# Recurrent gates as two row tiles, with the weight casts behind the gate curves on ScalarE

## The chip, the cores and the metric

One core of a Trainium2 chip runs the whole program. The metric is the device time of one launch in microseconds (us), taken as the median of several runs. TensorE multiplies; ScalarE, VectorE and GpSimd prepare its operands and empty its accumulators (PSUM); SyncE issues the loads.

## The reference

Two blocks follow one another on a 1024 x 1024 activation. The change lies in the first block's gated linear recurrence:

```
h = rms_norm(x, norm1_g);  z = h @ w_in;  lru_x, lru_gate, ... = split(z)
lru_x = causal_dwconv(lru_x, lru_conv_w) + lru_conv_b           # width 4
xh = lru_x.reshape(b, s, 16 heads, 64)
r = sigmoid(einsum('bshi,hij->bshj', xh, wa) + ba)              # 64 x 64 per head
i = sigmoid(einsum('bshi,hij->bshj', xh, wx) + bx)
log_a = -8 * r * softplus(-lam);  a = exp(log_a)
b = sqrt(-expm1(2 * log_a)) * (i * lru_x)
h_t = a_t * h_(t-1) + b_t                                       # scan over positions
y_lru = h * gelu(lru_gate)
```

Then come a gated short convolution, an output projection, a feed-forward part with convolution, and a second block with latent attention, pooling and layer norm. None of these is touched.

## The kernel before

Channels lie on the 128 partitions and the 1024 positions on the free axis. Each f32 matrix product is made of three products of split operands: `hi` is the operand cast to the matmul's type (fp32r), `lo` is the rest, and `matmul3` adds hi x hi, hi x lo and lo x hi, each as two matmuls of 512 columns. Every engine has a hand-written program of its own, and semaphores tie them together, so an engine's order of work is the order of its code.

The recurrence has 1024 channels in eight tiles of 128, each with two heads of 64. For tile c TensorE computes two projections of 48 matmuls: block `N_LRU` (the recurrence's input) into ps[0] and block `N_LRU + 1` (its gate) into ps[1]. Between them stand the gate products (`gates`) of the tile before: 12 matmuls into ps[2] (r) and ps[3] (i), with a 128 x 128 weight that holds two heads' 64 x 64 blocks on its diagonal and zeros beside them.

The weights of each block pass through two sets of buffers, even blocks through set 0 and odd ones through set 1: SyncE loads `w_raw`, ScalarE casts it to `w_hi` (`high`), GpSimd subtracts to give `w_lo` (`low`), and TensorE's `project` waits for `w_lo`. `high(N_LRU + 2, c)` prepares the next tile's first projection and can start once the current tile's first projection has released set 0. `high(N_LRU + 3, c)` does so for the second projection, in set 1.

ScalarE also makes the convolution's first tap (`conv_first`), the gate curves (two tanh of ps[2] and ps[3], then tanh, exp and square root with two table loads), the cast `xc_hi` of the convolved tile, and the gelu. VectorE does three further taps (`convolve`), the algebra and scan of the recurrence (`recur`), and the low halves for the gate products (`second_parts`). In PE's loop tile c is projected while ScalarE and VectorE work on tile c-1:

```
with act.Fori(1, LRU_TILES - 1) as c:
    conv_first(c, bass.ds(c, 1))          # its last statement: high(N_LRU + 2, c)
    gate_curves(c - 1, bass.ds(c - 1, 1))
    gate_weights(c, bass.ds(c, 1))
    gate_gelu(c, bass.ds(c, 1))           # high(N_LRU + 3, c), xc_hi, gelu
```

After the eight tiles TensorE has the last tile's gate products and twelve projections of the short convolution (`N_SC` onward), of which the first four write ps[0] to ps[3].

Of the kernel before, what the change touches and what calls it, by code (L numbers as in the profile page):

```python
# [16 lines left out]
P = 128  # L17
# [146 lines left out]
def program(nc, x, norm1_g, w_in, lru_conv_w, lru_conv_b, lru_wa, lru_ba, lru_wx, lru_bx, lru_lambda,  # L164
# [6 lines left out]
    with ctx:  # L171
# [26 lines left out]
        bd_raw = at("bd_raw", G0 + 8 * TILE, [2, LRU_TILES, P])  # L198
        bd_hi = at("bd_hi", G0 + 10 * TILE, [2, P], f32r)
        bd_lo = at("bd_lo", G0 + 11 * TILE, [2, P], f32r)  # L200
# [3 lines left out]
        gelu_gate = tile("gelu_gate", G0, 15)  # L204
        gelu_last = tile("gelu_last", G0, 8)
# [111 lines left out]
        half_bx = const("half_bx", 8)  # L317
# [20 lines left out]
        def sem(name):  # L338
            return ctx.enter_context(nc.semaphore(name))
# [21 lines left out]
        IDENT, BD_ZEROED, SMALL_CONST, ALL_CONST = 1, 2, 7, 23  # L361
# [12 lines left out]
        conv_base, conv_done, xc_hi_done, xc_lo_done = (sem("conv_base"), sem("conv_done"),  # L374
            sem("xc_hi_done"), sem("xc_lo_done"))
        bd_hi_done, ri_done, rt_done, it_done = (sem("bd_hi_done"), sem("ri_done"), sem("rt_done"),
            sem("it_done"))
        gelu_done, ex_done, s_done, root_s, y_done = (sem("gelu_done"), sem("ex_done"),
# [220 lines left out]
        def _(sp):  # L599
# [48 lines left out]
            sp.wait_ge(const_done, BD_ZEROED)  # L648
            for which, wg in enumerate((lru_wa, lru_wx)):
                heads = wg.rearrange("o (c e) i j -> (o e) i c j", e=2)  # L650
                for e in range(2):
                    sp.dma_start(bd_raw[64 * e:64 * e + 64, which, :, 64 * e:64 * e + 64],
                                 heads[e]).then_inc(bd_in, 16)
# [271 lines left out]
        def _(pool):  # L925
# [5 lines left out]
            nc.gpsimd.memset(bd_raw[:, :, :, :], 0.0).then_inc(const_done, 1)  # L931
# [99 lines left out]
        def _(act):  # L1031
# [64 lines left out]
            def conv_first(c, one):  # L1096
                act.wait_ge(block_done, read(N_LRU, c))
                nc.scalar.activation(xs[:, one, :], ps[0][:, :].unsqueeze(1), ACT.Identity,
                                     scale=col(V_CONVW + 24 + c), bias=col(V_CONVB + c)).then_inc(conv_base, 1)
                high(N_LRU + 2, c)  # L1100

            def gate_weights(c, one):
                nc.scalar.copy(bd_hi[:, :, :], bd_raw[:, :, one, :].rearrange("p w o n -> p w (o n)")
                               ).then_inc(bd_hi_done, 1)

            def gate_curves(c, one):

                act.wait_ge(ri_done, 2 * c + 1)
                nc.scalar.activation(scr[1][:, :], ps[2][:, :], ACT.Tanh, scale=0.5,
                                     bias=half_ba[:, one]).then_inc(rt_done, 1)  # L1110
                act.wait_ge(ri_done, 2 * c + 2)
                nc.scalar.activation(scr[2][:, :], ps[3][:, :], ACT.Tanh, scale=0.5,
                                     bias=half_bx[:, one]).then_inc(it_done, 1)

                act.wait_ge(rt_done, c + 1)
                nc.scalar.activation(scr[4][:, :], scr[1][:, :], ACT.Tanh, scale=kh[:, one],
                                     bias=kh[:, one]).then_inc(s_done, 1)
                nc.scalar.activation(scr[3][:, :], scr[1][:, :], ACT.Exp, scale=kx[:, one],
                                     bias=kx[:, one]).then_inc(ex_done, 1)
# [3 lines left out]
            def conv_high(one):  # L1123
                nc.scalar.copy(xc_hi[:, :].unsqueeze(1), xs[:, one, :]).then_inc(xc_hi_done, 1)

            def gate_gelu(c, one):
                act.wait_ge(conv_done, c + 1)
                if one is last:
                    conv_high(one)
                act.wait_ge(block_done, read(N_LRU + 1, c))  # L1130
                high(N_LRU + 3, c)
                if one is not last:
                    conv_high(one)
                if one is last:
                    act.wait_ge(xc_lo_done, c + 1)
                elif one is not first:
                    act.wait_ge(y_done, c)
                gelu = gelu_last if one is last else gelu_gate
                nc.scalar.activation(gelu[:, :], ps[1][:, :], ACT.Gelu_apprx_tanh).then_inc(gelu_done, 1)
# [3 lines left out]
            gate_weights(0, first)  # L1143
            gate_gelu(0, first)
            with act.Fori(1, LRU_TILES - 1) as c:
                conv_first(c, bass.ds(c, 1))
                gate_curves(c - 1, bass.ds(c - 1, 1))
                gate_weights(c, bass.ds(c, 1))
                gate_gelu(c, bass.ds(c, 1))
            c = LRU_TILES - 1  # L1150
            conv_first(c, last)
            gate_curves(c - 1, slice(c - 1, c))
            gate_weights(c, last)
            gate_gelu(c, last)


            act.wait_ge(y_done, c)
            gate_curves(c, last)

# [433 lines left out]
        def _(dve):  # L1593
# [3 lines left out]
            for free in (gu_done, gu_done, *gu_parked):  # L1597
                nc.vector.sem_inc(free, 1)
# [53 lines left out]
            step(V.tensor_scalar(half_bx[:, :], vec[:, V_BX:V_BX + 8], 0.5, None, ALU.mult))  # L1652
# [23 lines left out]
            def recur(c, one):  # L1676
                xc = xs[:, one, :].rearrange("p o t -> p (o t)")

                dve.wait_ge(ex_done, c + 1)
                step(V.tensor_scalar(scr[3][:, :], scr[3][:, :], 0.5, 0.5, ALU.mult, ALU.add))  # L1680
                step(V.scalar_tensor_tensor(out=scr[1][:, :], in0=scr[4][:, :], scalar=1.0, in1=scr[3][:, :],
                                            op0=ALU.add, op1=ALU.mult))
                step(V.scalar_tensor_tensor(out=scr[1][:, :], in0=scr[1][:, :], scalar=-2.0, in1=scr[3][:, :],
                                            op0=ALU.add, op1=ALU.mult))
                step(V.tensor_scalar(scr[3][:, :], scr[1][:, :], -2.0, -1.0, ALU.mult, ALU.add))
                dve.wait_ge(it_done, c + 1)
# [4 lines left out]
                step(V.tensor_tensor(root[:, :], root[:, :], scr[2][:, :], ALU.mult))  # L1691
                step(V.tensor_tensor_scan(xc, scr[3][:, :], root[:, :], 0.0, ALU.mult, ALU.subtract))
                dve.wait_ge(gelu_done, c + 1)
                V.tensor_tensor(xc, xc, (gelu_last if one is last else gelu_gate)[:, :], ALU.mult).then_inc(y_done, 1)

            def second_parts(c, one):
                dve.wait_ge(bd_hi_done, c + 1)
                step(V.tensor_tensor(bd_lo[:, :, :], bd_raw[:, :, one, :].rearrange("p w o n -> p w (o n)"),
                                     bd_hi[:, :, :].bitcast(f32), ALU.subtract))
                dve.wait_ge(xc_hi_done, c + 1)  # L1700
                V.tensor_tensor(xc_lo[:, :].unsqueeze(1), xs[:, one, :], xc_hi[:, :].bitcast(f32).unsqueeze(1),
                                ALU.subtract).then_inc(xc_lo_done, 1)
# [4 lines left out]
            with step.of(11).loop(LRU_TILES - 2) as i:  # L1707
# [4 lines left out]
            c = LRU_TILES - 1  # L1712
            convolve(c, last)
            second_parts(c, last)
            recur(c - 1, slice(c - 1, c))
            recur(c, last)

# [538 lines left out]
        def _(pe):  # L2256
# [79 lines left out]
            for n in range(3 * SC_TILES):  # L2336
                if n < 4:
                    pe.wait_ge((conv_done, gelu_done, rt_done, it_done)[n], LRU_TILES)
# [349 lines left out]
```

## Time and profile before

| | us |
|---|---|
| median of three runs | 1729.96 |
| lowest and highest run | 1727.75, 1732.75 |
| span of the profiled execution | 1726.5 |
| TensorE busy in the span | 1681.0 |
| VectorE, ScalarE, GpSimd busy | 1225.3, 792.4, 516.6 |

The profiled execution's own launch time is not listed beside its span. The span runs from its first to its last instruction, and the median of the three runs is 3.46 us above it. An engine's row in the profile gives busy time; a wait is what stands between the end of one instruction and the start of the next. Matmuls overlap, so their rate is read from the distance of their starts and not from the length of one.

### The profile page before, as it was taken

What the parts mean: (1) busy time and instruction counts of PE and PEld (TensorE: products, weight loads), DVE (VectorE), ACT (ScalarE), POOL (GpSimd) and SP (SyncE); (2) the same over time, 40 slices, a digit from 0 to 9 for tenths busy, and PEclk for the clock granted to TensorE, in tenths of its full rate; (3) what the DMA queues carried; (4) which work ended last, traced back from release to release, by engine and by line L of the source; (5) the groups of instructions that cost most, each with busy time, mean ns of one, the idle gap of its engine ahead of it and who ended that gap; (6) DMA issues with size and microseconds to landing.
All of it is one profiled execution on the core that took longest, in us unless ns stands there. A gap on an engine that the chain in (4) does not pass through costs nothing.

```text
span 1726.5 us, 20915 instructions
## 1 busy us (share of the span) xinstructions
PE 1681.0 (97%) x7556; PEld 1383.3 (80%) x7556; DVE 1225.3 (71%) x1442; ACT 792.4 (46%) x1038; POOL 516.6 (30%) x284
## 2 busy tenths in 40 slices
PE   7999999999999999999999999998999999999998
PEld 6888878888877888888888888886878877777776
DVE  6577772259999888888888789885636365666554
ACT  5466541235764434343434455553322146676531
POOL 4221222200015555554552000003432242345320
PEclk8999999999999999999999999999999999999999
DMA  8111112152422232222223876651321320110251
GB/s 259 49 36 49 40 45 74 37 201 80 152 81 76 83 97 73 84 84 87 73 86 125 317 237 199 219 159 43 122 74 61 85 86 25 37 49 25 102 215 73
DMA packets 161095, 176.96 MB, mean 102 GB/s; under 512 B 13566, under 2 KB 114692, under 8 KB 161028
## 3 DMA queue, kind: packets, MB, share of 16 engines
q1 hardware_dynamic: 158724, 167.67, 30.3%
q10 hardware_dynamic: 2304, 8.39, 1.3%
q8 instruction: 42, 0.69, 0.2%
q14 instruction: 25, 0.20, 0.0%
HBM read 140.38 MB, written 35.65 MB: 102 GB/s over the span
## 4 chain that ended last, share of the span: by engine, by line
PE 82%; DVE 10%; ACT 4%; issue 1%; POOL 1%; DMA 1%; POOLq 0%; DVEq 0%; ACTq 0%; SPq 0%
PE ps L921 28%; PE ps L2398 24%; PE ps L2352 18%; PE ps L2618 4%; PE ps L2603 3%; PE ps L2648 2%; PE ps L2588 1%; DVE lat L2109 1%; PE ps L2576 1%; DVE pt_lo L2203 1%; DVE prob L2185 1%; POOL z_lo L1015 1%; PE ps L2279 1%; DVE square_dve L1636 0%; ACT pt_hi L1548 0%
## 5 line engine op out<-in xcount | busy, mean ns | idle before, releaser
L945 POOL TENSOR_TENSOR w_lo<-w_raw,w_hi 128x1024 fp32r<-128x1024 f32 x52 | 135.8, 2614 | 623.0 <-ACT w_hi L1044 623.0
L2398 PE MATMUL ps<-hop_hi_P,wop_hi_P 128*128 128x512 f32 x672 | 262.5, 391 | 4.7 <-DVE u L1853 3.3
L2398 PE MATMUL ps<-hop_hi_P,wop_lo_P 128*128 128x512 f32 x672 | 261.5, 389 | 0.0
L2398 PE MATMUL ps<-hop_lo_P,wop_hi_P 128*128 128x512 f32 x672 | 261.5, 389 | 0.0
L921 PE MATMUL ps<-h_hi,w_hi 128*128 128x512 f32 x752 | 235.1, 394 | 11.3 <-DVE h_lo L1621 7.8
L951 POOL TENSOR_TENSOR wop_lo_P<-pair_sum,wop_hi_P 128x512 fp32r<-128x512 f32 x90 | 135.9, 1510 | 354.5 <-ACT wop_hi_P L1055 354.5
L921 PE MATMUL ps<-h_lo,w_hi 128*128 128x512 f32 x752 | 232.9, 391 | 0.0
L921 PE MATMUL ps<-h_hi,w_lo 128*128 128x512 f32 x752 | 232.7, 391 | 0.0
L921 PEld LDWEIGHTS ps<-h_hi,w_hi 128*128 128x128 f32 x752 | 141.4, 189 | 43.3 <-issue 14.0
L921 PEld LDWEIGHTS ps<-h_lo,w_hi 128*128 128x128 f32 x752 | 142.1, 189 | 29.8
L921 PEld LDWEIGHTS ps<-h_hi,w_lo 128*128 128x128 f32 x752 | 142.0, 189 | 29.7
L2398 PEld LDWEIGHTS ps<-hop_hi_P,wop_hi_P 128*128 128x128 f32 x672 | 126.1, 188 | 33.7 <-DVE u L1853 4.5
L2398 PEld LDWEIGHTS ps<-hop_hi_P,wop_lo_P 128*128 128x128 f32 x672 | 126.1, 188 | 26.3
L2398 PEld LDWEIGHTS ps<-hop_lo_P,wop_hi_P 128*128 128x128 f32 x672 | 126.1, 188 | 25.8
L2352 PE MATMUL ps<-dn_x_hi,dn_w_hi 128*128 128x512 f32 x336 | 131.0, 390 | 0.4 <-DVE dn_x_lo L1735 0.4
L2352 PE MATMUL ps<-dn_x_lo,dn_w_hi 128*128 128x512 f32 x336 | 130.7, 389 | 0.0
L2352 PE MATMUL ps<-dn_x_hi,dn_w_lo 128*128 128x512 f32 x336 | 130.7, 389 | 0.0
L1044 ACT CAST w_hi<-w_raw 128x1024 fp32r<-128x1024 f32 x52 | 54.3, 1048 | 130.6 <-PE ps L921 130.0
L1055 ACT CAST wop_hi_P<-pair_sum 128x512 fp32r<-128x512 f32 x96 | 58.8, 614 | 114.9 <-DVE pair_sum L1842 114.8
L951 POOL TENSOR_TENSOR wop_lo_P<-pair_raw,wop_hi_P 128x512 fp32r<-128x512 f32 x67 | 98.5, 1479 | 2.4 <-ACT wop_hi_P L1055 2.2
L1022 POOL TENSOR_SCALAR mask<-pos_f,vec 128x1024 f32<-128x1024 f32 x16 | 67.4, 4211 | 86.3 <-DVE stat L2185 78.1
L2352 PEld LDWEIGHTS ps<-dn_x_hi,dn_w_hi 128*128 128x128 f32 x336 | 63.1, 188 | 14.4 <-DVE dn_x_lo L1735 1.2
(350 smaller groups left out, 3337.9 us busy)
## 6 DMA issues: line engine op xcount, KB each, us to landing
pair_raw<-in_w_up SPq DMA_DIRECT2D x48, 512.0 KB, 4.6
w_raw<-in_w_in SPq DMA_DIRECT2D x46, 512.0 KB, 3.9
dn_raw<-gu_park SPq DMA_DIRECT2D x84, 256.0 KB, 3.9
dn_raw<-in_w_down SPq DMA_DIRECT2D x60, 256.0 KB, 3.1
gu_park<-up_cv SPq DMA_DIRECT2D x24, 512.0 KB, 2.6
out_raw<-in_w_out SPq DMA_DIRECT2D x30, 256.0 KB, 3.0
x_tok<-in_x SPq DMA_DIRECT2D x4, 1024.0 KB, 8.2
x_park<-xs SPq DMA_DIRECT2D x1, 4096.0 KB, 14.3
```

The source lines that it names most:

```text
L921: mm = nc.tensor.matmul(out_ap[:, t], w, x[:, t], start=a, stop=b)
L945: nc.gpsimd.tensor_tensor(lo[:, :], raw[:, :], hi[:, :].bitcast(f32), ALU.subtract).then_inc(w_lo_done, 1)
L951: nc.gpsimd.tensor_tensor(wop_lo[q][:, :, :], weight_part(q, pair), wop_hi[q][:, :, :].bitcast(f32), ALU.subtract).then_inc(wop_lo_done, 1)
L1015: nc.gpsimd.tensor_tensor(z_lo[e][:, k, :], raw, z_hi[e][:, k, :].bitcast(f32), ALU.subtract).then_inc(zp_lo_done, 1)
L1022: nc.gpsimd.tensor_scalar(mask[1][:, :], pos_f[:, :], vec[:, V_POS + u % NT:V_POS + u % NT + 1], MASKED, ALU.is_gt, ALU.mult).then_inc(mas ...
L1044: nc.scalar.copy(hi[:, :], raw[:, :]).then_inc(w_hi_done, 1)
L1055: nc.scalar.copy(wop_hi[q][:, :, :], weight_part(q, pair)).then_inc(wop_hi_done, 1)
L2352: mm = nc.tensor.matmul(dst, a[:, w], x[:, :], start=first, stop=last, skip_group_check=True)
L2398: mm = nc.tensor.matmul(dst, w[q][:, k, :], x[q][:, k, :], start=a, stop=b, skip_group_check=True)
L2603: mm = nc.tensor.matmul(dst, a[:, k, d], b[:, k, :], start=first, stop=last)
L2618: mm = nc.tensor.matmul(ps[t % 4][:, c], a[e][:, k, cols_t], b[e][:, k, c], start=first, stop=last)
L2648: mm = nc.tensor.transpose(ps[2][:, k * P:(k + 1) * P], prob[w % 3][:, k * P:(k + 1) * P], ident[:, :])
```

## The change

The two gate products use the 64 x 64 head weights themselves. `head_raw` holds, on partitions 0 to 63, the even head's wa and wx side by side, and on partitions 64 to 127 the odd head's wx and wa. A matmul takes 64 partitions of weights and of data; the even head goes to ps[2] and the odd one to ps[3], alternately. So r and i of a tile lie in halves of both banks, and ScalarE reads them with four tanh of 64 partitions, two of which cross to the other half. The zero fill of the weight buffer, and SyncE's wait for it, go.

VectorE takes the cast `xc_hi` from ScalarE and does `second_parts` before `recur`. The gelu has a buffer for each of the eight tiles, so it no longer waits for the tile before. In ScalarE's loop the cast `high(N_LRU + 2, c)` moves from the place behind `conv_first` to the place behind all gate curves, and `high(N_LRU + 3, c)` moves behind the gelu. A cut of the diff:

```diff
-        gelu_gate = tile("gelu_gate", G0, 15)
-        gelu_last = tile("gelu_last", G0, 8)
+        gelu_gate = tile("gelu_gate", G0, 0, f32, LRU_TILES)
+        r_curve = tile("r_curve", G0, 15)
...
-            sp.wait_ge(const_done, BD_ZEROED)
...
+                    first = 64 * (which ^ e)
+                    sp.dma_start(head_raw[64 * e:64 * e + 64, :, first:first + 64], heads[e]).then_inc(bd_in, 16)
...
-                high(N_LRU + 2, c)
...
-                act.wait_ge(ri_done, 2 * c + 1)
-                nc.scalar.activation(scr[1][:, :], ps[2][:, :], ACT.Tanh, scale=0.5,
-                                     bias=half_ba[:, one]).then_inc(rt_done, 1)
+                even, odd = slice(0, 64), slice(64, P)
                 act.wait_ge(ri_done, 2 * c + 2)
...
+                for head, bank in ((even, ps[2]), (odd, ps[3])):
+                    nc.scalar.activation(r_curve[head, :], bank[head, :], ACT.Tanh, scale=0.5,
+                                         bias=half_ba[head, one]).then_inc(rt_done, 1)
+                act.wait_ge(it_read, c + 1)
+                for head, other, bank in ((even, odd, ps[2]), (odd, even, ps[3])):
+                    nc.scalar.activation(scr[2][head, :], bank[other, :], ACT.Tanh, scale=0.5,
+                                         bias=crossed_bx[other, one]).then_inc(it_done, 1)
+
+            def decay_curves(c, one):
+
+                act.wait_ge(rt_done, 2 * c + 2)
+                act.wait_ge(scan_done, c + 1)
...
+            with act.Fori(1, LRU_TILES) as c:
+                before, one = bass.ds(c - 1, 1), bass.ds(c, 1)
+                conv_first(c, one)
+                gate_curves(c - 1, before)
+                gate_weights(c, one)
+                decay_curves(c - 1, before)
+                high(N_LRU + 2, c)
+                gate_gelu(c, one)
...
+                step(V.tensor_copy(xc_hi[:, :].unsqueeze(1), xs[:, one, :]))
                 dve.wait_ge(bd_hi_done, c + 1)
...
+                second_parts(c, bass.ds(c, 1))
                 recur(i, bass.ds(i, 1))
-                second_parts(c, bass.ds(c, 1))
...
-                matmul3(pe, ps[2], bd_hi[:, 0, :], bd_lo[:, 0, :], xc_hi, xc_lo, True, True).then_inc(ri_done, 1)
-                matmul3(pe, ps[3], bd_hi[:, 1, :], bd_lo[:, 1, :], xc_hi, xc_lo, True, True).then_inc(ri_done, 1)
+                for w, x, first, last in ((head_hi, xc_hi, True, False), (head_hi, xc_lo, False, False),
+                                          (head_lo, xc_hi, False, True)):
+                    for t in (T1, T2):
+                        for head, bank in ((slice(0, 64), ps[2]), (slice(64, P), ps[3])):
+                            mm = nc.tensor.matmul(bank[:, t], w[head, :], x[head, t], start=first, stop=last)
```

On ScalarE, in the body of the loop over tiles, this stands before the change. `w_hi_51` is `w_hi` of set 0 and `w_hi_52` that of set 1; `scr_259` to `scr_262` are scr[1] to scr[4]; rows of registers are left out.

```order
L1098 ACTIVATE xs<-ps,vec 128x1024
...
L1044 CAST w_hi_51<-w_raw_49 128x1024
...
L1109 ACTIVATE scr_259<-ps,half_ba 128x1024
...
L1112 ACTIVATE scr_260<-ps,half_bx 128x1024
...
L1116 ACTIVATE scr_262<-scr_259,kh 128x1024
...
L1118 ACT_TABLE_LOAD
L1118 ACTIVATE scr_261<-scr_259,kx 128x1024
L1121 ACT_TABLE_LOAD
L1121 ACTIVATE root<-scr_262 128x1024
...
L1103 COPY bd_hi<-bd_raw 128x256
...
L1044 CAST w_hi_52<-w_raw_50 128x1024
L1124 COPY xc_hi<-xs 128x1024
```

The same place after the change, from the first tap on, with rows of registers left out, as above:

```order
L1096 ACTIVATE xs<-ps,vec 128x1024
...
L1107 ACTIVATE r_curve<-ps,half_ba 64x1024
...
L1111 ACTIVATE scr_260<-ps,crossed_bx 64x1024
...
L1100 COPY head_hi<-head_raw 128x128
...
L1118 ACTIVATE scr_262<-r_curve,kh 128x1024
...
L1120 ACT_TABLE_LOAD
L1120 ACTIVATE scr_261<-r_curve,kx 128x1024
L1123 ACT_TABLE_LOAD
L1123 ACTIVATE root<-scr_262 128x1024
...
L1042 CAST w_hi_51<-w_raw_49 128x1024
...
L1127 ACTIVATE gelu_gate<-ps 128x1024
L1042 CAST w_hi_52<-w_raw_50 128x1024
```

L1107 and L1111 each stand twice in the program. The cast of set 0 moved from second place to behind the square root, and that of set 1 behind the gelu.

On TensorE, between the two projections of a tile, this stood (the first row is the first projection's last, the last row the second projection's first):

```order
L921 MATMUL ps<-h_hi,w_lo_53 128x512 x2
L921 MATMUL ps<-xc_hi,bd_hi 128x512 x2
L921 MATMUL ps<-xc_lo,bd_hi 128x512 x2
L921 MATMUL ps<-xc_hi,bd_lo 128x512 x2
...
L921 MATMUL ps<-h_hi,w_hi_52 128x512 x2
```

The three rows between stood twice, for ps[2] and for ps[3]. After the change the place is:

```order
L920 MATMUL ps<-h_hi,w_lo_53 128x512 x2
L2317 MATMUL ps<-xc_hi,head_hi 128x512 x4
L2317 MATMUL ps<-xc_lo,head_hi 128x512 x4
L2317 MATMUL ps<-xc_hi,head_lo 128x512 x4
...
L920 MATMUL ps<-h_hi,w_hi_52 128x512 x2
```

There are twelve matmuls of 512 columns in both; in the second, successive ones use different halves of the partitions and different banks. TensorE's place for them is unchanged.

On VectorE, in the loop after the third tap, this now stands:

```order
L1614 SCALAR_TENSOR_TENSOR xs<-ps,vec,xs 128x1021
...
L1692 COPY xc_hi<-xs 128x1024
...
L1694 TENSOR_TENSOR head_lo<-head_raw,head_hi 128x128
...
L1696 TENSOR_TENSOR xc_lo<-xs,xc_hi 128x1024
L1670 TENSOR_SCALAR scr_261<-scr_261 128x1024
```

Before, L1680 (the first row of `recur`) followed the third tap, and the two subtractions stood at the loop's end. The copy is new on VectorE.

## Rows read from the trace of the kernel before

**Rows 1.** The page: span, and each engine's busy time and share.
```profile
span 1726.5 us, 20915 instructions
PE 1681.0 (97%) x7556; PEld 1383.3 (80%) x7556; DVE 1225.3 (71%) x1442; ACT 792.4 (46%) x1038; POOL 516.6 (30%) x284
```
**Rows 2.** The windows of the recurrence stage: length, busy time (count) by engine, granted clock.
```profile
62.00:209.00 147.00, 147.00 (x650) 121.77 (x649) 111.09 (x84) 88.61 (x84) 34.76 (x12) 1.00 0.15 43
```
**Rows 3.** TensorE's timeline at one tile's gate products: start, length, instruction, count.
```profile
62.14 0.61 PE L921 MATMUL ps<-xc_hi,bd_hi 128*128 128x512 f32 x2
...
64.86 0.61 PE L921 MATMUL ps<-h_hi,w_hi 128*128 128x512 f32 x2
```
**Rows 4.** ScalarE's timeline, one iteration of its loop; in brackets the idle time before.
```profile
87.05 1.21 ACT L1098 ACTIVATE xs<-ps,vec 128x1024 f32 x1 [2.04 <-PE ps L921]
88.15 1.04 ACT L1044 CAST w_hi<-w_raw 128x1024 fp32r<-128x1024 f32 x1
89.09 1.12 ACT L1109 ACTIVATE scr<-ps,half_ba 128x1024 f32<-128x1024 f32 x1
...
91.09 1.25 ACT L1116 ACTIVATE scr<-scr,kh 128x1024 f32<-128x1024 f32 x1
92.35 1.28 ACT L1118 ACT_TABLE_LOAD   x1
93.65 1.24 ACT L1118 ACTIVATE scr<-scr,kx 128x1024 f32<-128x1024 f32 x1
94.91 1.28 ACT L1121 ACT_TABLE_LOAD   x1
96.20 1.06 ACT L1121 ACTIVATE root<-scr 128x1024 f32<-128x1024 f32 x1
97.17 0.39 ACT L1103 CAST bd_hi<-bd_raw 128x256 fp32r x1
...
111.52 1.21 ACT L1098 ACTIVATE xs<-ps,vec 128x1024 f32 x1 [2.04 <-PE ps L921]
```
**Rows 5.** GpSimd's timeline: low halves of the weights, with and without VectorE beside them.
```profile
89.26 2.41 POOL L945 TENSOR_TENSOR w_lo<-w_raw,w_hi 128x1024 fp32r<-128x1024 f32 x1 [8.73 <-ACT w_hi L1044]
...
224.03 3.37 POOL L945 TENSOR_TENSOR w_lo<-w_raw,w_hi 128x1024 fp32r<-128x1024 f32 x1 [10.18 <-ACT w_hi L1044]
```
**Rows 6.** ScalarE's groups of one shape: busy, mean length of casts on 64 partitions.
```profile
L1504 ACT CAST qr<-scr 64x1024 fp32r<-64x1024 f32 x4 | 4.2, 1048 | 5.1 <-DVE scr L2136 5.1
```
**Rows 7.** VectorE's timeline in the recurrence of the tile before the last.
```profile
221.93 0.69 DVE L1680 TENSOR_SCALAR scr<-scr 128x1024 f32<-128x1024 f32 x1
...
225.17 2.77 DVE L1685 TENSOR_SCALAR scr<-scr 128x1024 f32<-128x1024 f32 x1
...
234.09 1.23 DVE L1694 TENSOR_TENSOR xs<-xs,gelu_gate 128x1024 f32<-128x1024 f32 x1
```
**Rows 8.** TensorE's timeline: transposes of 128 columns, each with a weight load.
```profile
1625.40 1.04 PE L2648 MATMUL ps<-ident,prob 128*128 128x128 f32 x8
```
**Rows 9.** The stage's end: ScalarE's last tap, TensorE's stop at the third short-convolution projection.
```profile
209.22 1.21 ACT L1098 ACTIVATE xs<-ps,vec 128x1024 f32<-128x1024 f32 x1 [1.82 <-PE ps L921]
...
248.76 0.70 PE L921 MATMUL ps<-h_hi,w_hi 128*128 128x512 f32 x2 [1.50 <-POOL w_lo L945]
```
**Rows 10.** TensorE's timeline: restarts after three other idle times.
```profile
1185.65 1.19 PE L921 MATMUL ps<-h_hi,w_hi 128*128 128x512 f32 x2 [3.80 <-DVE h_lo L1621]
...
1404.20 0.70 PE L921 MATMUL ps<-h_hi,w_hi 128*128 128x512 f32 x2 [2.05 <-POOL w_lo L945]
...
1628.36 0.47 PE L2603 MATMUL ps<-pt_hi,v_hi 128*128 128x512 f32 x1 [1.92 <-DVE pt_lo L2203]
```
**Rows 11.** Windows behind these restarts; granted clock is third from the end.
```profile
1186.00:1188.00 2.00, 2.00 (x6) 1.49 (x6) 2.00 (x3) 1.13 (x2) 1.90 (x1) 0.50 0.00 0
...
1404.00:1406.00 2.00, 1.80 (x8) 1.55 (x9) 1.22 (x1) 1.39 (x2) 0.58 (x2) 1.00 0.79 279
...
1630.00:1632.00 2.00, 2.00 (x7) 1.52 (x6) 1.65 (x1) 1.27 (x2) 2.00 (x1) 0.50 0.00 0
```

More of the change, by code:

```diff
@@ L197, in program @@
         ysc = [tile(f"ysc{j}", G0, n) for j, n in enumerate((10, 11, 13, 14))]
-        bd_raw = at("bd_raw", G0 + 8 * TILE, [2, LRU_TILES, P])
-        bd_hi = at("bd_hi", G0 + 10 * TILE, [2, P], f32r)
-        bd_lo = at("bd_lo", G0 + 11 * TILE, [2, P], f32r)
+        head_raw = at("head_raw", G0 + 8 * TILE, [LRU_TILES, P])
+        head_hi = at("head_hi", G0 + 10 * TILE, [P], f32r)
+        head_lo = at("head_lo", G0 + 11 * TILE, [P], f32r)
         xc_hi = tile("xc_hi", G0, 12, f32r)
@@ L1121, in gate_curves @@
                 nc.scalar.activation(root[:, :], scr[4][:, :], ACT.Sqrt).then_inc(root_s, 1)
-            def conv_high(one):
-                nc.scalar.copy(xc_hi[:, :].unsqueeze(1), xs[:, one, :]).then_inc(xc_hi_done, 1)
             def gate_gelu(c, one):
-                act.wait_ge(conv_done, c + 1)
-                if one is last:
-                    conv_high(one)
                 act.wait_ge(block_done, read(N_LRU + 1, c))
+                nc.scalar.activation(gelu_gate[:, one, :], ps[1][:, :].unsqueeze(1), ACT.Gelu_apprx_tanh
+                                     ).then_inc(gelu_done, 1)
                 high(N_LRU + 3, c)
[L1132 to L1139, printed above, removed]
             first, last = slice(0, 1), slice(LRU_TILES - 1, LRU_TILES)
@@ L1143, in _ @@
             gate_weights(0, first)
+            high(N_LRU + 2, 0)
             gate_gelu(0, first)
[L1145 to L1149, printed above, removed]
-            c = LRU_TILES - 1
[L1151 to L1157, printed above, removed]
+            with act.Fori(1, LRU_TILES) as c:
[6 more added lines that the diff above has]
+                gate_gelu(c, one)
+            c = LRU_TILES - 1
+            act.wait_ge(ex_done, c)
             gate_curves(c, last)
+            decay_curves(c, last)
             def slice_high(f, n):
@@ L1595, in _ @@
             V = nc.vector
-            for free in (gu_done, gu_done, *gu_parked):
+            for free in (gu_done, gu_done, *gu_parked, it_read, scan_done):
                 nc.vector.sem_inc(free, 1)
@@ L1651, in _ @@
             V.tensor_scalar(half_ba[:, :], vec[:, V_BA:V_BA + 8], 0.5, None, ALU.mult).then_inc(setup_done, 1)
-            step(V.tensor_scalar(half_bx[:, :], vec[:, V_BX:V_BX + 8], 0.5, None, ALU.mult))
+            for head, other in ((slice(0, 64), slice(64, P)), (slice(64, P), slice(0, 64))):
+                step(V.tensor_scalar(crossed_bx[other, :], vec[head, V_BX:V_BX + 8], 0.5, None, ALU.mult))
             step(V.tensor_scalar(half_ps[:, :], vec[:, V_POOL:V_POOL + 4], 0.5, None, ALU.mult))
@@ L1690, in recur @@
                 step(V.tensor_tensor(root[:, :], scr[1][:, :], root[:, :], ALU.mult))
-                step(V.tensor_tensor(root[:, :], root[:, :], scr[2][:, :], ALU.mult))
-                step(V.tensor_tensor_scan(xc, scr[3][:, :], root[:, :], 0.0, ALU.mult, ALU.subtract))
+                V.tensor_tensor(root[:, :], root[:, :], scr[2][:, :], ALU.mult).then_inc(it_read, 1)
+                dve.wait_ge(it_read, c + 2)
+                V.tensor_tensor_scan(xc, scr[3][:, :], root[:, :], 0.0, ALU.mult, ALU.subtract).then_inc(scan_done, 1)
+                dve.wait_ge(scan_done, c + 2)
                 dve.wait_ge(gelu_done, c + 1)
-                V.tensor_tensor(xc, xc, (gelu_last if one is last else gelu_gate)[:, :], ALU.mult).then_inc(y_done, 1)
+                V.tensor_tensor(xs[:, one, :], xs[:, one, :], gelu_gate[:, one, :], ALU.mult).then_inc(y_done, 1)
             def second_parts(c, one):
+                dve.wait_ge(conv_done, c + 1)
+                if one is not first:
+                    dve.wait_ge(it_done, 2 * c)
+                step(V.tensor_copy(xc_hi[:, :].unsqueeze(1), xs[:, one, :]))
                 dve.wait_ge(bd_hi_done, c + 1)
-                step(V.tensor_tensor(bd_lo[:, :, :], bd_raw[:, :, one, :].rearrange("p w o n -> p w (o n)"),
-                                     bd_hi[:, :, :].bitcast(f32), ALU.subtract))
-                dve.wait_ge(xc_hi_done, c + 1)
+                step(V.tensor_tensor(head_lo[:, :].unsqueeze(1), head_raw[:, one, :], head_hi[:, :].bitcast(f32).unsqueeze(1),
+                                     ALU.subtract))
                 V.tensor_tensor(xc_lo[:, :].unsqueeze(1), xs[:, one, :], xc_hi[:, :].bitcast(f32).unsqueeze(1),
@@ L1706, in _ @@
             second_parts(0, first)
-            with step.of(11).loop(LRU_TILES - 2) as i:
+            with step.of(10).loop(LRU_TILES - 1) as i:
                 c = i + 1
                 convolve(c, bass.ds(c, 1))
+                second_parts(c, bass.ds(c, 1))
                 recur(i, bass.ds(i, 1))
-                second_parts(c, bass.ds(c, 1))
[L1712 to L1716, printed above, removed]
+            recur(LRU_TILES - 1, last)
             def slice_sums(f, n):
@@ L2321, in gates @@
             def gates():
-                matmul3(pe, ps[2], bd_hi[:, 0, :], bd_lo[:, 0, :], xc_hi, xc_lo, True, True).then_inc(ri_done, 1)
-                matmul3(pe, ps[3], bd_hi[:, 1, :], bd_lo[:, 1, :], xc_hi, xc_lo, True, True).then_inc(ri_done, 1)
+                for w, x, first, last in ((head_hi, xc_hi, True, False), (head_hi, xc_lo, False, False),
[3 more added lines that the diff above has]
+                            mm = nc.tensor.matmul(bank[:, t], w[head, :], x[head, t], start=first, stop=last)
+                            if last and t is T2:
+                                mm.then_inc(ri_done, 1)
             pe.wait_ge(v_done, 8)
```

25 lines of the change are left out of this document (9 added, 16 removed).

## The prediction

> **What bounds the kernel now.** I read the page first: TensorE is busy for 97% of the span and no other engine for more than 71% [rows 1]. Then the windows over the recurrence: in 147 us TensorE has no idle time at all, at its full clock of 2.4 GHz, while ScalarE has work for 88.6 us and VectorE for 111.1 us [rows 2]. So here only two things count: how long TensorE's own work takes, and whether what it waits for is ready in time. The timeline of TensorE gives the rate: the twelve gate matmuls take from 62.14 to 64.86, 2.72 us or 0.227 us each [rows 3]. A projection of 48 matmuls is then 10.88 us, and one tile is 2.72 + 2 x 10.88 = 24.48 us. ScalarE's loop repeats with just that period, from 87.05 to 111.52 [rows 4].
>
> I count time from the start of a tile's gate products, which is when its first projection is complete. ScalarE's first tap follows about 0.43 us later: two periods behind 62.14 is 111.10, and the tap stands at 111.52. I carry this 0.43 as the delay from TensorE to ScalarE. The cast of the next first-projection weights starts 1.10 us after the tap [rows 4] and GpSimd's low half 1.11 us after the cast [rows 5], takes 2.41, and is ready at 0.43 + 1.10 + 1.11 + 2.41 = 5.05 us. TensorE needs it only at 2.72 + 10.88 = 13.60. The cast therefore has 8.5 us of cover today, and it is this cover that the change uses up.
>
> **The gate products.** There are still twelve matmuls of 512 columns, now alternating between the two halves of the array's rows and between two banks. No row of this trace has such a pair. The lower bound is that they run one after the other, as now: 2.72 us. The upper gain is that two run side by side: six times 0.227, 1.36 us. Each pair also needs two weight loads. Eight transposes, each with its own load, take 1.04 us [rows 8], or 0.13 us each, so a pair's loads may take 0.26 us, and six pairs 1.56 us. I take 1.5, which saves 1.22 us a tile. The Trainium skill, in TensorEngine Tiling (Array Packing), Key Properties, says that different tiles load weights and multiply in parallel, but that a change of tiling mode drains the engine; no run here shows either yet. The chance of the serial case is kept as a rival.
>
> **ScalarE's queue and the cast.** This is the largest term. After the tap the queue now holds, ahead of the cast of set 0:
> - the wait for both gate products: 1.5 + 0.43 = 1.93;
> - four tanh on 64 partitions. Nothing of before shows a tanh of that form, but a cast on 64 partitions takes 1.048 us [rows 6], as long as one on 128 (1.04) [rows 4], so height does not help. Two tanh take from 89.09 to 91.09, 1.0 each [rows 4]: four make 4.0, to 5.93;
> - the cast of the head weights, half the columns of one that takes 0.39: 0.2, to 6.13;
> - from the third curve to the end of the square root, 91.09 to 97.17 [rows 4]: 6.08, to 12.2;
> - then the cast, and GpSimd 1.11 later: 13.3.
>
> GpSimd's subtraction takes 2.41 us at best and 3.37 at 224.03 [rows 5]. Beside the long one VectorE's L1685 takes 2.77 us [rows 7], against 0.69 for its sister L1680. In the new order VectorE's recurrence starts when the exponential ends, at about 9.9, so its L1685 stands at about 13.1 and meets GpSimd in the same way. I take 3.37, and allow 0.15 for the signal's way to TensorE: the weights are ready at **16.85**. TensorE is free for them at 1.5 + 10.88 = 12.38. It idles **4.5 us in each tile**, and the period is 16.85 + 10.88 = 27.73 instead of 24.48: +3.25.
>
> With the cast late, the next in ScalarE's queue are gelu and the cast of set 1. They follow at 13.2: a table load (1.28) and the gelu (1.0) to about 15.5, the cast to 16.5, GpSimd to about 20. TensorE wants them behind the next gate products, at 27.73 + 1.5 = 29.2, so this second cast remains covered.
>
> **VectorE.** The copy of `xc_hi` (like L1680, 0.69 us) and the early subtractions (1.23 us, like the last of [rows 7], and about 0.3) end near 9 us, ahead of the recurrence, whose exponential is not there before 9.9. They cost nothing. The recurrence takes 13.4 us from 221.93 to the end of 234.09 [rows 7] with one meeting with GpSimd in it; a second adds about 2. It ends at about 25.4, before the next tap at 28. If that cover were gone, only `convolve` would be late, and TensorE needs it some 10 us after its start. The gelu's own buffers remove a wait of ScalarE that delayed nothing on TensorE. The zero fill, SyncE's wait for it, and the two small setup instructions lie ahead of the stage, with nothing waiting: 0.
>
> **The sum at full clock.** The first gate products start where they did: the first cast has some 0.5 us less room, and VectorE's taps still end last. Six periods follow: 6 x 3.25 = +19.5. After the last, before: the tap at 209.22 puts the gate products at 208.79, and from there to 248.76 are 39.97 us, with a stop of 1.50 because ScalarE was still in the last curves [rows 9]. Now the first short-convolution projection starts at 16.85, as its weights come from the same late cast, and the third 2 x 10.88 later, at 38.61. Its own weights follow the last curves: two of these wait for the recurrence (21.8), the decay for the scan (24.1), which makes 30.2 for the curves and about 36 for the weights, so the stop of 1.50 is gone. That is -1.4. Sum: **+18.1 us**. What follows is bound by TensorE and shifts with it.
>
> **The clock.** Seven idle times are new, six of 4.5 us and one of 16.85 - 13.88 = 3.0. Of the idle times in this trace, one of 3.80 and one of 1.92 were followed by windows at a granted clock of 0.50, the lower level of 1.2 GHz, and one of 2.05, between full projections, by 1.00 [rows 10, 11]. After those two the lower level holds for about 3.2 us, which costs 1.6. None of the three is my case: long, but with dense work on both sides. The bounds are 0 and 7 x 1.6 = 11.2. I take about four falls: **+6**. So 1729.96 + 18.1 + 6 = 1754; against the profiled execution, a span of 1726.5 + 24 = 1750.6, and the same 3.46 us lie between.
>
> **The rivals.**
> - *All idle times drop the clock:* 1729.96 + 18.1 + 11.2 = **1759**. For it speaks the idle of 3.80; against it that what preceded that one was already light work. The Trainium skill has this as a rule (TensorE: Matmul & The Clock Gate, HAM oscillation): long waits between bursts of matmuls put the clock back each time. The row at 1404 shows only that 2.05 us is too short. Chance 0.22. No fall at all gives 1748.
> - *The row tiles do not run side by side:* the curves start 1.22 later, and since the idle time hides none of it, seven intervals grow by 1.22: +8.5, **1762**. For it: twelve matmuls remain, in the same order of issue; against it: they share neither rows nor bank. Chance 0.22.
> - *ScalarE's chain is shorter than summed, so the late cast stays covered:* **faster**. Place: from the gate products to GpSimd's low half. If a tanh on 64 partitions cost half (-2.0) and GpSimd ran at 2.41 (-1.0), the weights would be ready at 13.85: period 24.73, six times +0.25; the end at 13.88 + 21.76 = 35.64, -4.3; together **1727**, no difference. It turns faster below about 13.5; fully covered, at 12.38, it gives 8 x 1.22 + 1.5 less, **1719**. Against it stands the cast on 64 partitions at 1.048 us [rows 6]. Chance 0.06, and 0.04 for the strip of no change.
> - What is left, 0.46, is the forecast itself.
>
> **How the numbers follow.** Within 0.3%, 5 us, a measurement of this kernel can hardly tell a change from none. Slower collects the forecast, both slow rivals: 0.90; same 0.04; faster 0.06. The range goes from 1743 (forecast with no fall of the clock and GpSimd 1 us quicker in most tiles, 1748 - 5) to 1767 (the serial case with nearly all falls: 1762 + 5).
>
> **What would show it.** Right: TensorE's waits name GpSimd's `w_lo` six or seven times in this stage at about 4.5 us; ScalarE's cast of set 0 starts some 12 us after the gate products; its loop repeats every 28 us or a little more; a pair of gate matmuls starts within 0.05 us and twelve take about 1.5; granted clock of 0.5 in some windows behind the waits. Wrong: tanh rows at half the length, a cast that starts before 9 us, or TensorE without idle time.

## The result and the profile after

| | before | after |
|---|---|---|
| median of four runs, us | 1729.82 | 1760.92 |
| lowest and highest | 1727.75, 1732.75 | 1756.36, 1766.2 |
| span of the profiled execution | 1726.5 | 1758.3 |

The ratio is 1.0179 with a 95% interval of 1.016 to 1.0199: the change makes the kernel slower by 31 us. (The four runs before are the three behind the 1729.96 of the forecast and one more.)

Where TensorE now waits is told by its row of waits over the first 300 us (total, times, longest). Before, this wait was one of 1.50 us [rows 9].

```profile
PE ps L920 <- POOL w_lo L943: 25.6, 7, 3.9
```

The timeline of TensorE, reduced to the starts of the gate products and the restarts behind a wait, for the second and the fifth of the six idle times in the loop; the counterpart is [rows 3]:

```profile
90.46 0.73 PE L2317 MATMUL ps<-xc_hi,head_hi 64*128 64x512 f32 x4
...
107.09 1.22 PE L920 MATMUL ps<-h_hi,w_hi 128*128 128x512 f32 x2 [3.87 <-POOL w_lo L943]
...
120.54 0.73 PE L2317 MATMUL ps<-xc_hi,head_hi 64*128 64x512 f32 x4
...
198.14 1.22 PE L920 MATMUL ps<-h_hi,w_hi 128*128 128x512 f32 x2 [3.87 <-POOL w_lo L943]
...
212.13 0.73 PE L2317 MATMUL ps<-xc_hi,head_hi 64*128 64x512 f32 x4
```

From the gate products to the restart it is 16.63 us (the forecast had 16.85), and it is 16.62 to 16.64 in all six. From the restart to the next gate products it is 13.45 us and 13.99 us, where a projection had taken 10.88 (the other four are 12.72, 13.76, 13.96 and 12.46). The six periods from 61.10 to 241.21 are 180.1 us; before they were 6 x 24.48 = 146.9. That is +33.2 us, a little more than the whole loss (the spans differ by 31.8).

ScalarE's timeline in the same tile, against [rows 4]:

```profile
90.80 1.21 ACT L1096 ACTIVATE xs<-ps,vec 128x1024 f32 x1 [12.71 <-PE ps L920]
92.29 2.25 ACT L1107 ACTIVATE r_curve<-ps,half_ba 64x1024 f32<-64x1024 f32 x2 [0.29 <-PE ps L2317]
94.57 2.25 ACT L1111 ACTIVATE scr<-ps,crossed_bx 64x1024 f32<-64x1024 f32 x2
96.85 0.30 ACT L1100 CAST head_hi<-head_raw 128x128 fp32r x1
97.06 1.25 ACT L1118 ACTIVATE scr<-r_curve,kh 128x1024 f32<-128x1024 f32 x1
...
102.17 1.06 ACT L1123 ACTIVATE root<-scr 128x1024 f32<-128x1024 f32 x1
103.14 1.03 ACT L1042 CAST w_hi<-w_raw 128x1024 fp32r<-128x1024 f32 x1
```

The cast starts 12.68 us behind the gate products. Two tanh of half the height take 2.25 us together, so height saves nothing. Ahead of each first tap ScalarE stands idle, here for 12.71 us and 12.8 on average: it is not short of time, its work is in the wrong order.

GpSimd and VectorE, at the place where the forecast had them meet (against [rows 5] and [rows 7]):

```profile
104.25 2.79 POOL L943 TENSOR_TENSOR w_lo<-w_raw,w_hi 128x1024 fp32r<-128x1024 f32 x1 [23.25 <-ACT w_hi L1042]
```
```profile
104.14 0.69 DVE L1675 TENSOR_SCALAR scr<-scr 128x1024 f32<-128x1024 f32 x1
105.09 3.03 DVE L1677 SCALAR_TENSOR_TENSOR scr<-scr,xs 128x1024 f32<-128x1024 f32 x1 [0.25 <-DVE scr L1675]
108.15 3.28 DVE L1680 TENSOR_TENSOR root<-scr,root 128x1024 f32<-128x1024 f32 x1
```

They meet, but GpSimd needs 2.79 us and not 3.37, and VectorE's next two instructions take 3.03 and 3.28 us, where their like took 1.23 each before (at 99.02 and 100.28). That is not on TensorE's path.

The windows around the restart at 107.09, and one behind that at 198.14. The granted clock is third from the end:

```profile
105.00:107.00 2.00, 0.00 (x0) 0.00 (x0) 1.91 (x1) 1.99 (x3) 2.00 (x1) 0.58 0.00 0
107.00:109.00 2.00, 1.91 (x5) 1.53 (x6) 1.97 (x2) 0.44 (x1) 1.52 (x2) 0.50 0.26 52
109.00:111.00 2.00, 2.00 (x6) 1.61 (x5) 2.00 (x1) 0.00 (x0) 1.35 (x1) 0.50 0.70 210
111.00:113.00 2.00, 2.00 (x8) 1.54 (x7) 1.93 (x3) 0.00 (x0) 0.00 (x0) 0.72 0.62 178
...
202.00:204.00 2.00, 2.00 (x6) 1.52 (x6) 1.93 (x3) 0.00 (x0) 0.00 (x0) 0.50 0.58 171
```

The clock fell while TensorE was still idle (0.58 from 105 to 107 us). The lower level (1.2 GHz) then holds from the restart on, for some 5 us in the first case and 6 in the second, and the matmuls stand at twice their distance. All six idle times in the loop did this (behind the first of them the clock fell 0.3 us after the restart). Behind the seventh idle time, after the loop and of 2.38 us, the first matmuls still ran at the full rate; the clock fell 1 us after the restart (0.50 in the window from 259 to 261 us). A projection behind a wait at the full clock takes 11.11 us (shown below in the run with the short gap), so by their 12.46 to 13.99 us the six lost 1.61, 2.34, 2.65, 2.85, 2.88 and 1.35 us, 13.7 together.

### The profile page after: what moved, and what is told of

It is laid out like the page before. It is cut to its first block, busy times and chain, and to the rows that moved or that the text cites. A ratio compares the mean times of both kernels' runs of the same rounds, so it can differ in the third digit from the quotient of the medians.

```text
span 1758.3 us, 20990 instructions
## 1 busy us (share of the span) xinstructions
PE 1687.7 (96%) x7556; PEld 1381.2 (79%) x7556; DVE 1241.9 (71%) x1451; ACT 805.0 (46%) x1046; POOL 513.7 (29%) x283
## 4 chain that ended last, share of the span: by engine, by line
PE 71%; issue 12%; DVE 9%; ACT 3%; POOL 2%; DMA 1%; POOLq 0%; DVEq 0%; ACTq 0%; SPq 0%
PE ps L2394 24%; PE ps L920 18%; PE ps L2348 17%; PE ps L2614 4%; PE ps L2599 3%; PE ps L2644 1%; POOL w_lo L943 1%; PE ps L2584 1%; DVE lat L2100 1%; PE ps L2572 1%; DVE pt_lo L2194 1%; DVE prob L2176 1%; POOL z_lo L1013 1%; DVE square_dve L1625 0%; ACT pt_hi L1537 0%
## 5 line engine op out<-in xcount | busy, mean ns | idle before, releaser
L920 PE MATMUL ps<-h_hi,w_hi 128*128 128x512 f32 x752 | 242.8, 405 | 37.6 <-POOL w_lo L943 27.6
L920 PE MATMUL ps<-h_lo,w_hi 128*128 128x512 f32 x752 | 238.0, 398 | 0.0
L920 PE MATMUL ps<-h_hi,w_lo 128*128 128x512 f32 x752 | 237.7, 398 | 0.0
L920 PEld LDWEIGHTS ps<-h_lo,w_hi 128*128 128x128 f32 x752 | 145.7, 194 | 31.5
## 6 DMA issues: line engine op xcount, KB each, us to landing
x_park<-xs SPq DMA_DIRECT2D x1, 4096.0 KB, 14.6
```

The lines of the kernel that those rows point to most:

```text
L920: mm = nc.tensor.matmul(out_ap[:, t], w, x[:, t], start=a, stop=b)
```

## The experiments

Each is compared with runs of the kernel before on its own chip, whose medians were 1730.08 to 1731.0.

**The early cast.** One statement moves back; an extra wait, for an exponential long issued, keeps `r_curve` safe.

```diff
                 conv_first(c, one)
+                high(N_LRU + 2, c)
                 gate_curves(c - 1, before)
...
                 decay_curves(c - 1, before)
-                high(N_LRU + 2, c)
...
                 act.wait_ge(s_done, c + 1)
+                act.wait_ge(ex_done, c + 1)
```

> The changed kernel with one statement moved: the cast of the next first-projection weights stands right behind the first tap again, as before the change (and ScalarE waits for its exponential ahead of the square root). Theory: the late cast is the whole loss. Then TensorE never idles in the loop, all six lower-clock stretches (15.1 us) and idle times (6 x 3.9) go, and what is left of the change is the gate products at 1.59 instead of 2.72 us, eight times: -9.0, and up to 1 us less at the stage's end: 1720 us. Rival: the four tanh, VectorE's copy or the row tiles themselves cost as well; then it stays at 1730 or above.

Measured: 1722.29 us, ratio 0.9946 (0.9929 to 0.9963). The stage has no idle time on TensorE and the full clock, as the window over it shows:

```profile
62.00:204.00 142.00, 142.00 (x652) 114.22 (x650) 113.80 (x90) 96.42 (x90) 33.50 (x12) 1.00 0.15 44
```

So the statement's place is worth about 39 us, and the remaining parts of the change together are a gain. Its timeline shows what the gate products cost:

```profile
86.24 0.73 PE L2318 MATMUL ps<-xc_hi,head_hi 64*128 64x512 f32 x4
86.81 0.63 PE L2318 MATMUL ps<-xc_lo,head_hi 64*128 64x512 f32 x4
87.28 0.62 PE L2318 MATMUL ps<-xc_hi,head_lo 64*128 64x512 f32 x4
87.83 0.73 PE L920 MATMUL ps<-h_hi,w_hi 128*128 128x512 f32 x2
...
109.81 0.73 PE L2318 MATMUL ps<-xc_hi,head_hi 64*128 64x512 f32 x4
```

Twelve take 1.59 us (2.72 in [rows 3]), and the period is 23.57 against 24.48. The difference of 0.91, not 1.13, says that 0.2 us are given back outside the twelve: the two projections of a period take 21.98 us and not 21.76. Eight tiles: 7.3 us. The same kernel once more, beside the run with the tiles apart at the end of this section:

> The early cast once more, beside the run above and in more rounds: it stands for the version that beats both kernels, and for the difference to the tiles apart on one chip. All theories: 1722 us as before, 0.994 to 0.995 of the kernel before.

Measured: 1721.59 us, ratio 0.995 (0.9933 to 0.9967). This version beats both kernels.

**The cast ahead of the third curve.** It moves 6.1 us up from where the change has it; the extra wait of the early cast is kept.

```diff
                 gate_weights(c, one)
+                high(N_LRU + 2, c)
                 decay_curves(c - 1, before)
-                high(N_LRU + 2, c)
```

> The changed kernel with the cast behind the four tanh and the cast of the head weights, but ahead of the third curve, exponential and square root: 6.1 us sooner than in the change. The weights are ready at about 10.5, TensorE wants them at 12.47. Theory of a cover that is used up and then costs one for one: no idle time, the same 1722 us as with the cast behind the first tap. Rival: every place further back costs its share; then 1726 to 1735.

Measured: 1721.22 us, ratio 0.994 (0.992 to 0.9959), the same as the early cast although four tanh now stand ahead of it. The weights are ready later than summed, 11.14 us behind the gate products (93.53 + 3.43 - 85.82) and not 10.5, and still 1.4 us ahead of TensorE:

```profile
85.82 0.73 PE L2318 MATMUL ps<-xc_hi,head_hi 64*128 64x512 f32 x4
...
93.53 3.43 POOL L943 TENSOR_TENSOR w_lo<-w_raw,w_hi 128x1024 fp32r<-128x1024 f32 x1 [10.98 <-ACT w_hi L1042]
```

The lateness costs nothing until the cover of TensorE's own work is used up.

**The short gap.** The cast stands between the exponential and the square root, where `decay_curves` calls what it is handed; the extra wait of the early cast is kept.

```diff
-                decay_curves(c - 1, before)
-                high(N_LRU + 2, c)
+                decay_curves(c - 1, before, lambda: high(N_LRU + 2, c))
```

> The changed kernel with the cast one place earlier, between the exponential and the square root with its table load: 2.26 us sooner. The weights are then ready 14.4 us behind the gate products instead of 16.64, and TensorE idles 1.9 instead of 4.2 us. Period 25.3 against 24.48: six times 0.8, less 3 at the stage's end. Theory that an idle time of 2 us between full projections leaves the clock alone, as in the trace before at 1404: 1732 us. Rival that it drops the clock as the longer one does (the last wait of 2.4 us did): 6 x 2 us more, 1744.

Measured: 1742.59 us, ratio 1.0065 (1.0043 to 1.0087), near the rival, though not quite by its sum. The idle time is as summed. The timeline has one restart that kept the clock and one that lost it:

```profile
75.57 0.73 PE L920 MATMUL ps<-h_hi,w_hi 128*128 128x512 f32 x2 [1.88 <-POOL w_lo L943]
86.68 0.73 PE L2318 MATMUL ps<-xc_hi,head_hi 64*128 64x512 f32 x4
...
127.06 0.73 PE L920 MATMUL ps<-h_hi,w_hi 128*128 128x512 f32 x2 [1.87 <-POOL w_lo L943]
...
139.80 0.73 PE L2318 MATMUL ps<-xc_hi,head_hi 64*128 64x512 f32 x4
```

11.11 us in the first case, 12.74 in the second, behind idle times of the same length. The first two of the six kept the clock, the four behind them lost it, at 1.6 us each: 6.5 us and not the rival's 12. The rest of the rival's number came from the period, which is 25.74 us where the clock was kept and not 25.3. So an idle time of 1.9 us can go either way, and the one row at 1404 [rows 10] was no proof that it is harmless. What decides it, this trace does not show.

**The filled gap.** The cast stays late; 17 matmuls whose result is overwritten run while TensorE would idle.

```diff
                 pe.wait_ge(conv_done, c)
+                for k in range(17):
+                    nc.tensor.matmul(ps[0][:, T1], h_hi[:, k % 8, 0:P], h_hi[:, k % 8, T1], start=True, stop=True)
                 project(N_LRU, c, ps[0], h_hi, h_lo)
```

> The changed kernel, cast still late, with 17 matmuls of 512 columns (17 x 0.227 = 3.9 us, their sums are overwritten by the projection that follows) in front of each first projection from the second tile on, where TensorE idles 3.87 us. Theory: the stretches at half clock come from the idle time alone. Then the weights arrive as late as now, but the six projections behind take 10.9 instead of 12.5 to 14.0 us: -15 us, 1746 us. Rival: the matmuls behind the gap are slow for another reason (the load that starts there, VectorE, GpSimd); then 1761 us.

Measured: 1756.36 us, ratio 1.0139 (1.0121 to 1.0158), less of a gain than expected. The expectation had overlooked that the loop's first turn has no gap: there the 17 matmuls only delay, and the first gate products stand at 65.88 instead of 61.10. The last of the loop stand 8.6 us sooner than in the change (232.64), but the span is only 3.0 us shorter, so more is lost behind the stage. The loop itself did what the theory says:

```profile
93.69 0.73 PE L2317 MATMUL ps<-xc_hi,head_hi 64*128 64x512 f32 x4
...
106.28 4.01 PE L2325 MATMUL ps<-h_hi 128*128 128x512 f32 x17
110.35 0.74 PE L920 MATMUL ps<-h_hi,w_hi 128*128 128x512 f32 x2
...
121.50 0.73 PE L2317 MATMUL ps<-xc_hi,head_hi 64*128 64x512 f32 x4
```

The weights are as late as in the change (110.35 - 93.69 = 16.66 us), yet the projection takes 11.15 us. Without the 17 matmuls ahead of the first turn:

> The changed kernel, cast late, with the 17 matmuls behind each second projection of the loop and not ahead of the first one, so that the first tile's wait for VectorE isn't lengthened by them; they also fill the last idle time of 2.4 us. Theory: the clock falls through idle time alone. Then the seven stretches at half clock (15.1 + 1.2 us) go; the period is 16.7 + 10.9 = 27.6, and the last filling is 1.5 us longer than what it fills: 1760.9 - 16.3 + 1.5 = 1746 us. In the run that filled the first tile too, the periods were 27.8 and the rest of its loss lay outside the stage. Rival: it stays above 1754, because clock falls move to other places.

Measured: 1751.97 us, ratio 1.0123 (1.0096 to 1.0151), 9 us under the change and not 15. The window over the loop's part of the trace shows no lost clock:

```profile
60.00:300.00 240.00, 239.70 (x1083) 192.31 (x1082) 165.34 (x118) 130.76 (x121) 50.94 (x18) 1.00 0.14 39
```

The change has 0.92 there. The period is 27.8 and not 27.6, 1 us over six. Some of the rest lies behind the stage: windows of 4 us at 504, 512 and 516 us have granted clocks of 0.57, 0.79 and 0.78, some 3.4 us of lost time, and the change has none below full there. No wait stands right ahead of these falls (the last one before 504 us is of 0.67, at 494.35). Each follows a stretch of matmuls of one column, of 2.6 us here and of 3.5 us from 509.79 on:

```profile
500.02 0.28 PE L2410 MATMUL ps<-meanw,scr 128*128 128x1 f32 x2
...
502.62 0.49 PE L2397 MATMUL ps<-hop_hi_P,wop_hi_P 128*128 128x512 f32 x1
...
504.51 0.63 PE L2397 MATMUL ps<-hop_lo_P,wop_hi_P 128*128 128x512 f32 x1
504.94 0.63 PE L2397 MATMUL ps<-hop_hi_P,wop_lo_P 128*128 128x512 f32 x1
```

The traces of the kernel before and of the change have the same two stretches without a fall; those of all nine experiments have a fall in or right behind one of them or both. So lateness and clock are separated: with the clock kept, a period is 3.3 us longer than before, and the clock adds 2.3.

**The late cast alone**, in the kernel before.

```diff
-                high(N_LRU + 2, c)
 
             def gate_weights(c, one):
...
                 gate_weights(c, bass.ds(c, 1))
+                high(N_LRU + 2, c)
                 gate_gelu(c, bass.ds(c, 1))
```

> The kernel before with one statement moved: the cast of the next first-projection weights stands behind the square root and the cast of the gate weights, as in the change. Everything else is as before: 128 x 128 gate weights, two tanh, ScalarE's cast of the convolved tile. Theory: the loss needs the late cast and the two extra tanh together. The weights are ready at 3.0 (second tanh, behind the second gate product) + 1.0 + 6.1 + 0.3 + 1.1 + 3.1 = 14.6 against a need at 13.60: an idle time of 1.1 us, six times: +6 us, 1736 or 1737 us with the clock untouched. Rival: the late cast alone makes nearly the whole loss, +20 us or more.

Measured: 1741.13 us, ratio 1.0054 (1.0032 to 1.0075). In the stage the idle times are there, but shorter than the 1.1 us of the expectation:

```profile
87.63 0.70 PE L921 MATMUL ps<-xc_hi,bd_hi 128*128 128x512 f32 x2
...
101.79 0.73 PE L921 MATMUL ps<-h_hi,w_hi 128*128 128x512 f32 x2 [0.31 <-POOL w_lo L945]
...
112.81 0.73 PE L921 MATMUL ps<-xc_hi,bd_hi 128*128 128x512 f32 x2
```

The period is 25.2, +0.7, and the clock stays full through the stage, also behind a wait of 1.90 us at its end. The stop of [rows 9] stands at 255.53 instead of 248.76, +6.8. That is near the theory's +6, but in part by luck: the six periods give 4.4, and a wait of 1.19 us for VectorE's `xc_lo` (at 228.86) had not been foreseen. The medians differ by 10.1 us and the two profiled spans by 14.6. What is above 6.8 comes later, where this execution's clock was low from 500 to 508 and from 1184 to 1204 us (the kernel before has 1176 to 1192). That part wasn't predicted. A kernel's time carries some us of such falls elsewhere; whether the shift of the stage brought these is not shown.

**The tiles in turn.** The gate products with the early cast, issued bank by bank.

```diff
-                for w, x, first, last in (...):
-                    for t in (T1, T2):
-                        for head, bank in ((slice(0, 64), ps[2]), (slice(64, P), ps[3])):
+                for head, bank in ((slice(0, 64), ps[2]), (slice(64, P), ps[3])):
+                    for w, x, first, last in (...):
+                        for t in (T1, T2):
```

> As the run with the early cast, but the gate matmuls are issued bank by bank: six on the lower half of the rows, then six on the upper half, so that hardly two can run side by side. Theory: the gain of the row tiles is that neighbours in the queue overlap. Then the twelve take about 2.7 us instead of 1.59 and the kernel is 8 to 9 us slower than the run with the early cast, near 1729. Rival: the queue overlaps tiles over a distance, or a tile of half the rows is faster by itself; then it stays within 2 us of it.

Measured: 1729.41 us, ratio 0.9989 (0.9977 to 1.0001). The total came out, but not by the mechanism stated. The rows of the upper six, from 87.04, lie among those of the lower six:

```profile
86.47 0.73 PE L2318 MATMUL ps<-xc_hi,head_hi 64*128 64x512 f32 x2
87.04 0.39 PE L2318 MATMUL ps<-xc_lo,head_hi 64*128 64x512 f32 x1
87.04 0.49 PE L2318 MATMUL ps<-xc_hi,head_hi 64*128 64x512 f32 x1
...
88.62 0.73 PE L920 MATMUL ps<-h_hi,w_hi 128*128 128x512 f32 x2
```

Twelve take 2.15 us, midway: TensorE's queue does overlap tiles over some distance. The period is 24.13, 0.56 more; over eight tiles 4.5 us of the 7. For the rest, the clock of this execution was low from 1172 to 1196 us, that of the early cast only from 1172 to 1184. So a wait was set between the halves:

```diff
+                    if bank is ps[3]:
+                        pe.wait_ge(ri_done, 2 * c - 1)
```

> As the run with the tiles in turn, and TensorE waits between them until the six matmuls of the lower rows are complete, so that none can run side by side. The tiles in turn took 2.15 us for twelve instead of 1.59, with starts of both halves mixed: the queue reaches over six matmuls. Theory: a tile of half the rows is no faster by itself, and the whole gain is overlap. Then six take 1.4 us, the twelve 2.7 plus 0.3 to 0.5 us for the wait, the period is 24.8 to 25 instead of 23.57, and the kernel is 10 us slower than with the early cast: 1732. Rival: 64-row matmuls are issued faster even alone; then the twelve stay near 2.2 and the kernel near 1728.

Measured: 1736.62 us, ratio 1.0034 (1.0023 to 1.0045), the theory's mechanism and 5 us more than its sum.

```profile
86.06 0.73 PE L2320 MATMUL ps<-xc_hi,head_hi 64*128 64x512 f32 x2
...
87.77 0.73 PE L2320 MATMUL ps<-xc_hi,head_hi 64*128 64x512 f32 x2
...
89.35 0.73 PE L920 MATMUL ps<-h_hi,w_hi 128*128 128x512 f32 x2
```

Six take 1.71 us, waits included, and twelve 3.29; the period is 25.27. A matmul on half the rows is no faster by itself (its distance is the usual 0.23 us), and the gain is overlap alone. This run is 15 us above the early cast beside it, of which 8 x 1.7 = 13.6 is the gate products'.

## Why the prediction was right, and which term was too small

The measured 1760.92 lies in the range, and the direction and the chain from the late cast to TensorE's idle time were the forecast's. The point of 1754 was 7 us low: the clock went the way of a rival and cost 15.4 us and not 6, and the first gate products came 1.0 us sooner.

- **The gate products.** Forecast 1.5 us for twelve, measured 1.59, and the runs with the tiles in turn and apart show that the overlap is what gives it. The Trainium skill's statement (TensorEngine Tiling (Array Packing), Key Properties) that tiles work in parallel and that a change of mode drains the engine agrees with the trace in its first half: 1.59 us for twelve. Of the drain the trace has only the 0.2 us in which the projections around them are longer, and that is no proof: with the late cast alone, where all matmuls take 128 rows, the gate products behind a restart begin with a pair of the same 0.73 us (at 112.81).
- **The late cast.** Forecast: weights ready after 16.85 us; measured 16.63. Two errors cancel: the four tanh took 4.56 us with what lies between them and not 4.0, and GpSimd 2.79 and not 3.37. Reckoned as the forecast did, from the end of a projection of 10.88 us, the idle time is 107.09 - 92.05 - 10.88 = 4.2 us and not 4.5 (3.87 by the profile's ends). Six full-clock periods come to 6 x (16.63 + 11.11 - 24.48) = 19.6 us; the forecast was 19.5, with 10.88 for the projection behind the restart.
- **The cover.** That the place of the cast costs nothing until the cover is used up is shown by the same time at two places, 1722 and 1721 us. That the four tanh matter is shown by the kernel before with the cast late: there the weights come 14.2 us behind the gate products (101.79 - 87.63), here 16.6, and the period grows by 0.7 us there and, at the full clock, by 3.3 here.
- **The clock: the step that failed.** "I take about four falls: +6." Behind all seven idle times it dropped, and in the loop a fall cost 2.3 us on average, not 1.6: together 13.7 us, and about 1.7 for the last. The rival "all idle times drop the clock", 1759 us, is what happened, and its 11.2 was too small as well. The price had been read from stretches of 3.2 us; after these waits the lower level held for up to 6. The filled gap shows that the idle time is the cause: same lateness, projections at 11.15 us. The Trainium skill's rule on long waits between bursts (TensorE: Matmul & The Clock Gate, HAM oscillation) agrees with this trace for the six waits of 3.87 us. The measurements go beyond it: shorter waits of 2.38 us (here) and 1.9 us (four of six with the short gap) dropped the clock too.
- **The stage's end.** Forecast -1.4 us. The gate products start 1.04 us sooner than before, and a wait behind the stage moved from 475.88 to 508.42, 32.5 us; with 33.2 for the periods this leaves +0.4 for the stage's end, of which the last fall of the clock is 1.7. Without that fall it is -1.3, as forecast. The 1.04 us at the start were not: the forecast had the first gate products start where they did.
- **VectorE** was off the path, as forecast: its cast took 0.69 us, and `second_parts` ended ahead of the exponential.
- **Not settled:** why idle times of 1.9 us drop the clock in four of six cases, and why the stretches of one-column matmuls in the feed-forward part do so in some traces and not in others. No run here varied their moment alone. Nor does one separate VectorE's cast, the gelu's buffers and the later second cast from the gate products in the early cast's gain of 9 us, of which the shorter periods explain 7.3.

## What to carry to other kernels

An engine with idle time is not free to reorder: before moving an instruction back in its queue, add up what stands ahead of it and compare that with the work that covers it. Up to that sum the move costs nothing; beyond it each microsecond is paid in every turn. A new wait of TensorE of about 2 us or more between full projections must also be priced with the clock behind it: here 2.3 us on top of each 3.87, and 1.6 on top of 1.9 in four of six. A gain of 1 us a tile in TensorE's work is easily lost so.

## What the runs showed of the hardware

- Matmuls on the lower and the upper 64 rows, into different banks, ran side by side: twelve of 512 columns in 1.59 us when alternated, 2.15 when six follow six, 3.29 with a wait between. The middle number was unexpected: in that run the first matmul of the upper rows started at 87.04, together with the third of the lower ones, so the overlap reached over several places of the queue.
- Around an idle time of 3.87 us behind full-clock work the granted clock fell, and stayed at its lower level for between 3 and 6 us of dense work, each time. Around 1.88 us it did in four of six, around 0.3 us never (six times). With 3.87 us it fell before the restart, once 0.3 us behind it; with 2.38 and 1.9 us it fell 1 to 1.5 us behind it.
- Matmuls of one column for 2.6 and 3.5 us, with no wait among them, had a fall in them or right behind them in nine of eleven traces.
- The first projection behind a semaphore wait takes 11.11 us at the full clock against 10.88 in the unbroken stream of the kernel before. With the early cast, where nothing waits, the projections between the 64-row gate products take 10.99 on average, so about half of the difference is there without a wait.
- ScalarE takes 1.115 us for a tanh of 1024 columns on 64 partitions, as on 128, also where it writes to the other half. The starts stand wider, though: four in 4.56 us, where two on 128 partitions took 2.0 [rows 4].
